# Memory's keys and values and the condition product moved between stages, and the first expert loop's products reshaped

### What is the reference?

```python
# first block, twice (l = 0, 1); mem does not depend on x
x = x + rms_norm(mixer(rms_norm(x, g[0])), g[1])
h = rms_norm(x, g[2])
kv = (rms_norm(mem, mem_norm) @ wkv)          # 256 x 512: keys, values
x = x + rms_norm(softmax(q(h) @ k.T / 8) @ v @ wo, g[3])
x = x + rms_norm(square(relu(rms_norm(x, g[4]) @ w1)) @ w2, g[5])
# second block: shift, scale and gate come from one vector c alone
shift, scale, gate = split(c @ w_ada + b_ada)  # 3 x 1024
h = rmsnorm(x, norm_pre) * (1 + scale) + shift
x = x + gate * rmsnorm(branches(h) @ w_out, norm_post)
# third block, twice: every expert is computed, 16384 of them
s = q(xn) @ sub_keys;  idx = top_k of the sums;  g = softmax(top_s)
out = sum over the chosen of g * gelu(xn . expert_down) * expert_up
```

### What does the change do?

The keys and values of the memory (4 tiles) are computed on TensorE right behind each mixer's sum, while the chain of sum and norm runs on ScalarE and VectorE; the memory's norm factors are computed once, in the first mixer, and its transposes run in each mixer ahead of its output product. The condition product, 24 tiles, is cut into four parts of six, each behind one of the four sums of the cross attentions and MLPs, with the weights as the stationary operand and one column of c as the moving one; the gate is spread to a row later, by eight matmuls. `Norm` and `AddNormed` are cut into pieces with points between them at which tiles are rounded and split; a Sqrt of a constant opens each boundary on ScalarE. In the first expert loop one 512-column matmul takes `ring_high` against both halves of h, and one of 256 columns takes `ring_low`; ScalarE copies both halves of the bank to SBUF, GpSimd adds them, and ScalarE applies Gelu one tile later.

```diff
     def cross(l):
-        tiles(a["xa_wq"][l])
         tiles(a["xa_wkv"][l][:, 0:256])
         wide(a["xa_wkv"][l][:, 256:512])
+        tiles(a["xa_wq"][l])
...
+    def condition(i):
+        whole.add(len(out))
+        tiles(a["w_ada_2"][0][:, 768 * i:768 * i + 768])
...
+    condition(0)
     mlp(0)
+    condition(1)
...
     cross(1)
+    condition(2)
     mlp(1)
+    condition(3)
...
+class Boundary:
+    def act_at(self, A, point, first):
+        if point == 3:
+            self.c.round_through(A, first + 1)
+    def dve_at(self, V, point, first):
+        if point == 3:
+            self.c.split_through(V, first + 1)
+    def pe_between(self, T):
+        c = self.c
+        for i in range(8):
+            T.matmul(c.ps[7][:, S:S + P], c.ident[:, :], c.ident[:, :], start=True, stop=True)
...
         for t in range(NT):
             if t and self.sums:
-                for i in range(8):
-                    T.matmul(c.ps[7][:, S:S + P], c.ident[:, :], c.ident[:, :], start=True, stop=True)
+                self.side.pe_between(T)
             T.wait_ge(*self.scaled.at(t))
...
     def act(self, A):
         c = self.c
+        if self.sums:
+            A.activation(c.stat[:, 16:17], c.ones[:, 0:1], ACT.Sqrt)
         for t in range(NT):
             if self.sums:
-                self.sums.act_half(A, t)
+                self.sums.act_squares(A, t)
+                if t == 0:
+                    self.side.act_at(A, 0, self.next_tile)
+                self.sums.act_root(A, t)
+                if t == 1:
+                    self.side.act_at(A, 2, self.next_tile)
             for i in (2 * t, 2 * t + 1):
                 if i == 0 or self.ready[i] != self.ready[i - 1]:
                     A.wait_ge(*self.ready[i])
...
                 A.activation(c.work[:, t, at], self.src[:, t, at], ACT.Square, scale=D ** -0.5,
                              accum_out=c.stat[:, 8 + i:9 + i]).then_inc(self.squared.sem, 1)
             self.act_root(A, t)
+            if self.sums:
+                self.side.act_at(A, 1 + 2 * t, self.next_tile)
         for j in range(KT):
             high = self.dst[0][:, j, :]
             if self.gained:
+        if self.sums:
+            self.side.act_at(A, 4, self.next_tile)
     def dve(self, V):
         c = self.c
         v = c.v
         for t in range(NT):
             if self.sums:
-                self.sums.dve_half(V, t)
+                self.sums.dve_weigh(V, t)
+                if t == 0:
+                    self.side.dve_at(V, 0, self.next_tile)
+                self.sums.dve_add(V, t)
+                if t == 1:
+                    self.side.dve_at(V, 2, self.next_tile)
             V.wait_ge(*self.squared.at(2 * t + 1))
             V.tensor_scalar(c.stat[:, 12 + 2 * t:13 + 2 * t], c.stat[:, 8 + 2 * t:9 + 2 * t], c.stat[:, 9 + 2 * t:10 + 2 * t],
                             EPS, ALU.add, ALU.add).then_inc(self.mean.sem, 1)
...
             V.wait_ge(*v.last())
             V.tensor_scalar(c.diag[:, t, :], c.ident[:, :], c.stat[:, 13 + 2 * t:14 + 2 * t], None,
                             ALU.mult).then_inc(self.scaled.sem, 1)
+            if self.sums:
+                self.side.dve_at(V, 1 + 2 * t, self.next_tile)
+        for w in self.params:
+            V.wait_ge(*w)
         for j in range(KT):
             high, low = (d[:, j, :] for d in self.dst)
...
+    def act_squares(self, A, t):
         c = self.c
         for i in (2 * t, 2 * t + 1):
-            if self.before[i]:
-                A.wait_ge(*self.before[i])
+            if t == 0 and self.before[2 + i]:
+                A.wait_ge(*self.before[2 + i])
             A.wait_ge(*(self.weighed.at(i ^ 1) if i % 2 else self.acc.half(t)))
-            A.activation(c.ps[i][:, :], c.ps[4 + i][:, :], ACT.Square, scale=D ** -0.5,
+            A.activation(c.ps[2 + i % 2][:, :], c.ps[4 + i][:, :], ACT.Square, scale=D ** -0.5,
                          accum_out=c.stat[:, i:i + 1]).then_inc(self.squared.sem, 1)
-        x = c.stat[:, 4 + t:5 + t]
+    def act_root(self, A, t):
+        x = self.c.stat[:, 4 + t:5 + t]
         A.wait_ge(*self.mean.at(t))
         A.activation(x, x, ACT.Sqrt).then_inc(self.root.sem, 1)
...
+class Memory:
...
+    def act(self, A, junk):
+        A.wait_ge(*self.landed.end())
+        for t in range(NT):
+            for half in range(2):
+                at = slice(half * 512, (half + 1) * 512)
+                A.activation(junk[:, t, at], self.mem[:, t, at], ACT.Square, scale=D ** -0.5,
+                             accum_out=self.stat[:, 2 * half + t:2 * half + t + 1]).then_inc(self.squared.sem, 1)
+        A.wait_ge(*self.mean.end())
+        A.activation(self.stat[:, 6:8], self.stat[:, 6:8], ACT.Sqrt).then_inc(self.root.sem, 1)
+    def dve(self, V):
+        c, v, st = self.c, self.c.v, self.stat
+        V.wait_ge(*self.squared.end())
+        V.tensor_tensor(st[:, 4:6], st[:, 0:2], st[:, 2:4], ALU.add).then_inc(*v.tick())
+        V.wait_ge(*v.last())
+        V.tensor_scalar(st[:, 6:8], st[:, 4:6], EPS, None, ALU.add).then_inc(self.mean.sem, 1)
+        V.wait_ge(*self.root.end())
+        V.reciprocal(st[:, 8:10], st[:, 6:8]).then_inc(*v.tick())
+        V.wait_ge(*v.last())
+        for t in range(NT):
+            V.tensor_scalar(self.diag[:, t, :], c.ident[:, :], st[:, 8 + t:9 + t], None, ALU.mult).then_inc(self.scaled.sem, 1)
+class MemoryTurn:
...
+    def pe(self, T):
+        T.wait_ge(*self.memory.scaled.end())
+        for j in range(KT):
+            if j % 2 == 0 and self.before[j // 2]:
+                T.wait_ge(*self.before[j // 2])
+            for t in range(NT):
+                ins = T.matmul(self.bank(j, t, P), self.memory.mem[:, t, j * P:(j + 1) * P], self.memory.diag[:, t, :],
+                               start=True, stop=True)
+            ins.then_inc(self.turned.sem, 1)
+    def act(self, A):
+        for j in range(KT):
+            A.wait_ge(*self.turned.at(j | 1))
+            A.activation(self.memT[0][:, j, :], self.bank(j), ACT.Copy,
+                         scale=self.gain[:, j:j + 1]).then_inc(self.high.sem, 1)
+    def dve(self, V):
+        for j in range(KT):
+            V.wait_ge(*self.high.at(j | 1))
+            V.scalar_tensor_tensor(self.memT[1][:, j, :], self.bank(j), self.gain[:, j:j + 1],
+                                   self.memT[0][:, j, :].bitcast(F32), ALU.mult, ALU.subtract).then_inc(self.low.sem, 1)
...
+class MemoryKeys(Boundary):
+    def pe(self, T):
+        c, memT = self.c, self.turn.memT
+        T.wait_ge(*self.turn.low.end())
+        T.wait_ge(*self.before[0])
+        for j in range(2):
+            T.wait_ge(*c.ready(self.g + j))
+            w = c.weights(self.g + j)
+            for k in range(KT):
+                ins = mm3(T, c.ps[0][:, j * S:(j + 1) * S], block_of(w, k * P, P), tile_of(memT, k), k == 0, k == KT - 1)
+            ins.then_inc(c.used, 1)
+        T.wait_ge(*self.before[1])
+        for i in range(2):
+            T.wait_ge(*c.ready(self.g + 2 + i))
+        for t in range(NT):
+            for k in range(KT):
+                ins = mm3(T, c.ps[1][:, t * S:(t + 1) * S], tile_of(memT, k, t * P, P),
+                          block_of(c.weights(self.g + 2 + k // 4), k % 4 * S, S), k == 0, k == KT - 1)
+                if t == 1 and k % 4 == 3:
+                    ins.then_inc(c.used, 1)
...
+    def act_at(self, A, point, first):
+        c = self.c
+        if point <= 3:
+            c.round_through(A, self.g + 1 + point)
+        if point == 3:
+            A.wait_ge(*c.done(self.g + 1))
+            A.activation(self.turn.kT[:, :, :].rearrange("p j s -> p (j s)"), c.ps[0][:, :], ACT.Copy).then_inc(self.made.sem, 1)
+            c.round_through(A, first + 1)
+            A.wait_ge(*c.done(self.g + 3))
+            A.activation(self.turn.v[:, :, :].rearrange("p t s -> p (t s)"), c.ps[1][:, :], ACT.Copy).then_inc(self.made.sem, 1)
+    def dve_at(self, V, point, first):
+        if point <= 3:
+            self.c.split_through(V, self.g + 1 + point)
+        if point == 3:
+            self.c.split_through(V, first + 1)
...
         qbT, kbT = self.qkbT[:, 0:4, :], self.qkbT[:, 4:8, :]
         self.attn_b.pe(T, half_scores(qbT, kbT, lambda u: u // 2, lambda u: u // 2, self.causal),
                        token_values(self.causal, lambda u, k: self.vb[:, k, (u // 2) * P:(u // 2 + 1) * P]))
+        self.mem_turn.pe(T)
         self.t_ob.pe(T, self.ob_scaled.end())
...
             A.activation(self.o_feat[:, j, :], c.ps[j][:, 0:S], ACT.Copy).then_inc(self.oa_made.sem, 1)
+        self.w_vb.round_ahead(A)
+        self.memory.act(A, c.work)
         for t, at, ps in self.w_vb.on_act(A):
             A.activation(self.vb[:, t, at:at + 512], ps, ACT.Copy).then_inc(self.w_vb.out.sem, 1)
...
         A.wait_ge(*self.attn_b.end())
         self.hrms.act(A, view(self.ob, 0, [[P, 4], [512, NT], [1, P]]))
+        self.mem_turn.act(A)
         self.split.act(A)
...
         self.w_vb.split_ahead(V)
```

(204 more changed lines are left out.)

194 lines of the change are left out of this document (97 added, 97 removed).

### What does the profiler show before the change?

The page is one execution under the profiler, slowest core; times in us unless marked ns, Lnnn a source line. Parts: engine busy times, 40 slices in busy tenths (PEclk is TensorE's granted clock), DMA queues, the critical chain, the costliest instruction groups (busy, mean ns, idle before and its releaser), DMA issues.

```text
span 3623.9 us, 63941 instructions
## 1 busy us (share of the span) xinstructions
PE 3330.0 (92%) x21656; PEld 3013.3 (83%) x21656; DVE 2347.5 (65%) x4945; ACT 1828.0 (50%) x3251; POOL 67.3 (2%) x131
## 2 busy tenths in 40 slices
PE   7889998998969899887999988999989999979999
PEld 6679877998959879776999976888769999968887
DVE  3656665652689734565577788666654777796665
ACT  3454455332525525534555576555545555585544
POOL 0200020000000000000000000000000000000000
PEclk9899999998979999998999999999979999999999
DMA  5235533555515463333555521655425555505554
GB/s 181 70 117 183 183 119 117 177 183 195 175 41 169 140 218 123 126 122 105 177 183 181 184 87 64 203 193 194 169 66 170 183 181 182 171 0 180 192 194 152
DMA packets 149526, 548.16 MB, mean 151 GB/s; under 512 B 16666, under 2 KB 16714, under 8 KB 148880
## 3 DMA queue, kind: packets, MB, share of 16 engines
q1 hardware_dynamic: 143136, 521.21, 42.7%
q0 software_dynamic: 6256, 25.12, 1.9%
HBM read 543.06 MB, written 3.20 MB: 151 GB/s over the span
## 4 chain that ended last, share of the span: by engine, by line
PE 52%; issue 35%; DVE 10%; ACT 3%; POOL 0%; DMA 0%; DVEq 0%; ACTq 0%; POOLq 0%
PE bank L534 15%; PE bank L535 15%; PE bank L536 14%; DVE acc L2081 2%; DVE ring_low L466 1%; PE bank L1186 1%; PE bank L2023 1%; PE bank L2602 1%; DVE second_hot L3727 1%; PE bank L594 1%; DVE first_hot L3722 1%; PE bank L1334 1%; PE bank L1323 1%; PE bank L821 0%; ACT work_tok L612 0%
## 5 line engine op out<-in xcount | busy, mean ns | idle before, releaser
L466 DVE TENSOR_TENSOR ring_low<-ring,ring_high 128x1024 fp32r<-128x1024 f32 x943 | 1144.6, 1223 | 575.2 <-ACT ring_high L460 571.5
L534 PE MATMUL bank<-h_feat_low,ring_high 128*128 128x256 f32 x4032 | 1154.8, 286 | 29.6 <-DVE ring_low L466 18.6
L535 PE MATMUL bank<-h_feat_high,ring_low 128*128 128x256 f32 x4032 | 1148.5, 285 | 0.0
L536 PE MATMUL bank<-h_feat_high,ring_high 128*128 128x256 f32 x4032 | 1148.0, 285 | 0.0
L460 ACT ACTIVATE ring_high<-ring 128x1024 fp32r<-128x1024 f32 x943 | 980.7, 1051 | 111.7 <-PE bank L536 101.9
L534 PEld LDWEIGHTS bank<-h_feat_low,ring_high 128*128 128x128 f32 x4032 | 781.7, 194 | 38.0 <-DVE ring_low L466 21.0
L535 PEld LDWEIGHTS bank<-h_feat_high,ring_low 128*128 128x128 f32 x4032 | 781.7, 194 | 2.6
L536 PEld LDWEIGHTS bank<-h_feat_high,ring_high 128*128 128x128 f32 x4032 | 781.5, 194 | 0.0
L534 PE MATMUL bank<-ring_low,hid_high 128*128 128x512 f32 x1280 | 500.4, 391 | 5.3 <-DVE hid_low L3758 4.4
L535 PE MATMUL bank<-ring_high,hid_low 128*128 128x512 f32 x1280 | 499.9, 391 | 0.0
L536 PE MATMUL bank<-ring_high,hid_high 128*128 128x512 f32 x1280 | 499.4, 390 | 0.0
(11 more groups left out here) (541 smaller groups left out, 3769.7 us busy)
## 6 DMA issues: line engine op xcount, KB each, us to landing
ring<-stream SPq DMA_DIRECT2D x994, 512.0 KB, 3.3
row<-rows POOLq DMA_DIRECT2D x16, 512.0 KB, 5.1
bias_c<-bias_by_distance POOLq DMA_DIRECT2D x1, 3072.0 KB, 14.3
mem<-mem POOLq DMA_DIRECT2D x2, 1024.0 KB, 5.3
x_kept<-x_tok POOLq DMA_DIRECT2D x2, 1024.0 KB, 5.8
x_tok<-x_kept POOLq DMA_DIRECT2D x2, 1024.0 KB, 5.9
bias_a<-bias_by_distance POOLq DMA_DIRECT2D x1, 1536.0 KB, 9.0
x_tok<-x POOLq DMA_DIRECT2D x1, 1024.0 KB, 5.4
```

Source lines behind the costliest of these rows:

```text
L466: V.tensor_tensor(self.low[:, g % RING, :], self.ring[:, g % RING, :], self.high[:, g % HIGH, :].bitcast(F32), ALU.subtract).then_inc(self ...
L534: T.matmul(out, lh, rl, start=start, stop=False, **kw)
L535: T.matmul(out, ll, rh, start=False, stop=False, **kw)
L536: return T.matmul(out, lh, rh, start=False, stop=stop, **kw)
```

### What were the times without the change?

| what | before |
|---|---|
| median of 3 executions | 3623.67 us |
| the profiled execution: time / span | 3625.7 / 3623.9 us |
| granted TensorE clock, share of full | 0.961 |
| PE busy | 3330.0 us (92%), 21656 matmuls |
| DVE / ACT busy | 2347.5 us (65%) / 1828.0 us (50%) |
| POOL busy | 67.3 us (2%) |
| DMA | 548.16 MB, mean 151 GB/s |
| chain that ended last | PE 52%, issue 35%, DVE 10%, ACT 3% |

### Faster or slower?

The edit saved 1.1% of the run time.

The kernel takes 3582.97 us (median of 4, 3574.41 to 3592.16) against 3625.89 us before (median of 4). The ratio is 0.9886, 95% interval 0.9862 to 0.991: faster by 43 us, where 87 us were predicted, and outside the range of 3515 to 3565 us. The profiled execution took 3574.41 us, the fastest of the four; its span is 3572.4 us, 51.5 us under the 3623.9 us of the profiled execution before.

A forecast was written before the change was run, and what follows sets the result against it. TensorE was taken to bound the kernel, busy nearly everywhere but at stage boundaries. Gains of 18 (expert loops), 44 (condition product), 22 (memory) and 3 us (Sqrt) summed to 87 us, so 3537 us, range 3515 to 3565 us.

The forecast's parts named there:

- Condition product: Chain from 822.38 to 873.35 us: its removal saves 50 us; less 4 us at four boundaries, 2 us gate's row: net 44 us.
- the price of the four parts in their new place: Four boundaries: 96 matmuls at no more than 0.12 us, 11.5 us beside about 11 us idle; 4 us charged.
- The 2 us charged for the gate's row: Condition product: 2 us taken off its gain for the gate's row.
- Memory: From the queries to the first score: 18.8 us go, less 5 us longer chain and 3 us transposes; net 11 us, twice.
- the overlap: Memory's keys and values: 96 matmuls, 11.5 us, run beside 11.2 us of idle TensorE.
- Expert loops: Tile falls from 2.88 to 2.78 us, 256 tiles save 27 us; less 5 us and 4 us, net 18 us.
- the pair of matmuls: Expert loops: a 512-column and a 256-column matmul take 0.227 + 0.120 us, eight pairs make a tile of 2.78 us.
- The stall at each turn of eight tiles: Expert loop: the last Gelu of a turn waits for GpSimd's sum before the next rounding; 5 us taken off.
- The early Sqrt: Boundaries: the earlier Sqrt table on ScalarE adds perhaps 3 us of gain.
- The rival: Expert loop: GpSimd's hop paces every tile, costing 0.9 us on each of 256; 3785 us; chance of slower 0.03.

### Why was the prediction right about the direction and wrong about the size?

The kernel was predicted to gain 87 us and gained 43 us. The main cause is the condition product behind the four sums: with one moving column per matmul, TensorE's granted clock drops from 1.00 to 0.50 while it works without a gap, and a part takes 16.9 us. With the same column read 80 times over, and nothing else changed in the work, a part takes 10.7 us at a granted clock of 1.00 and the kernel 3553.06 instead of 3582.97 us: 30 of the 44 us that were missing. The memory's products, which were thought to fit beside the chain and stood half behind it, are the second cause.

- **Condition product, predicted 44 us net.** That taking it out of its place ahead of the second block's norm gives some 50 us was right: that stretch fell by 41.1 us, and by 47.7 us with 80 columns (172.1 to 124.4 us), with its own quarter of the product in both. The step that failed is the price of the four parts in their new place: at no more than 0.12 us for a matmul a part was to take 11.5 us beside an idle of about 11 us, and 4 us were charged for all four. The 0.12 us held for 256 columns in the expert loop at a clock of 1.00, and for 128 columns in the condition product of before (45.97 us / 384, granted clock 0.93). One-column matmuls began at 21 in 2 us and ended at 11 in 2 us, 0.18 us each, at a granted clock of 0.50; the 32 matmuls of the norm's transposes then started at that clock and took 5.4 us. The three stages that open with such a part (first MLP, odd mixer, second MLP) grew by 8.2, 9.3 (11.4 less 2.1 for the memory's transposes) and 8.5 us, so the net was 41.1 - 26.0 = 15 us. The 2 us charged for the gate's row were priced by no run. The Trainium skill, Perfetto Trace Analysis, section Matmul Optimizations, says that the matmul engine "dynamically scales power based on utilization, so it's important that matmuls execute back-to-back in batches". The trace agrees that the clock changes (1.00 and 0.50 in the windows), but back-to-back was not enough here: the 96 matmuls stood without a gap and the clock halved all the same.
- **A second part of the same step.** Even at full clock the product is too long for its place: with 12 of the 96 matmuls of each part left the kernel took 3537.54 us, 15.5 us less than with 80 columns. TensorE starts the product 2.7 us behind the first weighing of the sum (VectorE's first step in the chain of sum and norm), and at full clock ends it 10.7 us later, at 13.4 us. The first half's transposes, which could have started at 5.5 us, come behind it, and VectorE's chain waits for it too, as it adds the product's bias in its middle: the second half's factors are ready after 14.5 us, against 10.7 us with the product all but gone.
- **Memory, predicted 22 us, came to some 12 us.** That the memory's norm, keys and values leave the path behind the queries was right, and so, nearly, were the 5 us by which the rounding and splitting would lengthen the chain of the norm: it grew by 4.2 us (10.8 to 14.9 us to its last factors). The step that failed is the overlap: 96 matmuls, 11.5 us, were to lie beside 11.2 us of idle TensorE. The 48 value products can start only behind the last split, at 211.60 us, 0.7 us ahead of the last factors, and in TensorE's order they stand ahead of the norm's transposes. The 11.2 us were no pure idle either: the first half's 16 transposes ran in them, and now they too stand behind the products. So from the sum's first weighing to the next stage's first product it is 26.2 us instead of 12.6, 13.6 us more and not 5. With 18 of the 96 matmuls left it was 22.1 us, and the kernel took 3570.41 us. The two cross attentions gained 5.8 and 9.2 us; less 2.1 us in the odd mixer, where the first transposes of the memory stand between the last values and the sum (19.7 us from those values to the mark before, 21.7 after), and 0.8 us in the even one, which is within the spread of that stretch.
- **Expert loops, predicted 18 us.** Putting the old expert stage back cost 9.6 us by the medians, 13.0 us by the profiles. The term that was mis-sized is the pair of matmuls: summed from two loops of equal matmuls it was 0.347 us, and alternating it took 2.83 / 8 = 0.353 us. So a tile went from 2.88 to 2.83 us, and 256 tiles save 13.6 us (ScalarE's roundings stand 2.880 and 2.827 us apart in the middle of the loop) where 27 were forecast, before what the prediction took off. With the eight 512-column matmuls in one run a tile took 2.79 us, close to the 2.78 us forecast, and the kernel 3570.39 us. The stall at each turn of eight tiles, for which 5 us were taken off, did not appear: over the first loop the tiles came 2.83 us apart in the mean, turns included, though the last Gelu of a turn waited 0.8 us for GpSimd.
- **The early Sqrt, predicted 3 us,** takes 1.1 us out of the chain at a boundary where a table load stood in it: with the product all but left out the second half's factors were ready after 10.7 us, before after 11.8 us. At the boundary behind the first MLP, where none stood, they were ready after 11.0 and 11.1 us. Its sum over the kernel was priced by no run of its own.
- The rival, that the hop over GpSimd paces every tile, did not come: its addition takes 0.91 us in the mean, and ScalarE applies the Gelu one tile later, 2.83 us on.

By the two profiles the whole is 51.5 us, more than the 43 us of the medians, as the profiled execution of the changed kernel was its fastest. Term by term it is about 15 us (condition) and 12 us (memory) up to the Exp of the mLSTM gates, 12 us for the expert stage, and 12.3 us in everything else behind that Exp. The prediction had no more than the 3 us of the early Sqrt for these last; the earlier Sqrt and the rounding at the later boundaries may explain them, but no run took those apart. That the 3 us were too few hid part of what the other three terms missed, which is luck.

### What carries over to other kernels?

Work that fills a gap on TensorE can cost the clock even where it keeps the engine busy: look at the granted clock of the gap. Here a product with one moving column was faster with the same column read 80 times. Price a matmul from rows with its own shape, its own neighbours and its own clock. A gap on one engine is filled for free only if the feeding work (rounding, splitting) finds gaps on the other engines too, and if the filling ends before the chain does; what stands last in it, the value products here, is what the next stage waits for. When two traces are compared at a boundary, measure to the same event in both: "the first transpose" was the first half's in one and the second half's in the other.

### What did the runs show of the hardware?

- 96 matmuls of one moving column, issued without a gap, did not hold the clock: 1.00 to 0.50 between 252 and 254 us in the boundary shown. With 80 columns it was 1.00 over the same boundary (250 to 276 us). The Trainium skill, TensorE: Matmul & The Clock Gate, Part 1 (The HAM clock gate), knows two levels of the clock, 1.2 and 2.4 GHz; the windows agree, 0.50 and 1.00, with values between only where a window holds the change.
- A 512-column matmul followed by a 256-column one on other weights: the pair takes 0.353 us in alternation and 0.349 us (2.79 / 8) in runs of eight.
- GpSimd's addition of 128x256 fp32 took 733 to 1529 ns, 800 in the median, while VectorE was busy beside it; no run isolates the cause of the spread.
- The two loops before loaded ScalarE's tables at every turn (32 loads on the Gelu's line); in the changed loops, which have the first turn of eight tiles outside of the hardware loop, there are 2. No run isolates which part of the change did it. The loads were off the path: TensorE was busy for 365.89 of 366 us of the loop before.
